# A two-layer streaming encoder on one core: small products of two chunked recurrences regrouped, and the gate after the second LayerNorm started row by row

**Profile.** How to read it: one execution, slowest core, us unless ns; L and a number is a source line. 1 busy time by engine, 2 the same in 40 slices (tenths; PEclk the granted TensorE clock), 3 DMA queues, 4 the chain that set the end, 5 groups by cost and what they waited for, 6 DMA issues and landing times.

```text
span 3804.2 us, 77146 instructions
## 1 busy us (share of the span) xinstructions
PE 3470.9 (91%) x32798; PEld 3311.5 (87%) x32798; DVE 1799.3 (47%) x2223; ACT 1116.3 (29%) x1679; POOL 1115.6 (29%) x506
## 2 busy tenths in 40 slices
PE   8998787999999999889997877888799999999979
PEld 7988676999999999889996445888789999999979
DVE  1562553675544544755412225333367444544574
ACT  2365453241112111331023335333233112111142
POOL 2332311543333333333332000000244333333323
PEclk9999898999999999999998998999999999999989
DMA  3111002211111111112211013001221111111112
GB/s 130 50 59 58 2 0 83 67 51 44 44 44 39 44 44 44 46 63 86 89 67 48 1 41 108 18 18 36 102 62 45 44 44 44 39 44 44 44 40 72
DMA packets 69648, 194.75 MB, mean 51 GB/s; under 512 B 23328, under 2 KB 24608, under 8 KB 68832
## 3 DMA queue, kind: packets, MB, share of 16 engines
q1 hardware_dynamic: 57536, 150.76, 12.6%
q10 hardware_dynamic: 11936, 41.34, 2.8%
HBM read 163.82 MB, written 28.25 MB: 50 GB/s over the span
## 4 chain that ended last, share of the span: by engine, by line
PE 82%; DVE 7%; ACT 5%; issue 4%; ACTq 0%; DMA 0%; POOL 0%; DVEq 0%; SPq 0%; POOLq 0%; PEldq 0%
PE PS L743 57%; PE PS L998 8%; PE PS L760 7%; PE PS L775 1%; PE PS L1384 1%; PE PS L1008 1%; PE PS L1474 1%; ACT XH L1739 1%; ACT Y L1740 1%; DVE XL L2353 1%; PE PS L1362 1%; PE PS L1429 1%; PE PS L1359 1%; PE PS L1344 0%; PE PS L921 0%
## 5 line engine op out<-in xcount | busy, mean ns | idle before, releaser
L743 PE MATMUL PS<-XH,WHI 128*128 128x274 f32 x4320 | 1254.7, 290 | 11.4 <-ACT RN L1611 6.3
L743 PE MATMUL PS<-XL,WHI 128*128 128x274 f32 x4320 | 1254.0, 290 | 0.0
L743 PE MATMUL PS<-XH,WLO 128*128 128x274 f32 x4320 | 1252.0, 290 | 0.0
L855 POOL TENSOR_TENSOR WHI<-RAW,EPS 128x1024 fp32r<-128x1024 f32 x234 | 454.0, 1940 | 2462.4 <-PE PS L743 1417.8
L743 PEld LDWEIGHTS PS<-XH,WHI 128*128 128x128 f32 x4320 | 817.6, 189 | 14.3 <-issue 8.0
L743 PEld LDWEIGHTS PS<-XL,WHI 128*128 128x128 f32 x4320 | 819.2, 190 | 0.0
L743 PEld LDWEIGHTS PS<-XH,WLO 128*128 128x128 f32 x4320 | 818.5, 189 | 0.0
L858 POOL TENSOR_TENSOR WLO<-RAW,WHI 128x1024 fp32r<-128x1024 f32 x234 | 605.5, 2588 | 18.4
L743 PE MATMUL PS<-HH,WHI 128*128 128x274 f32 x1280 | 372.0, 291 | 0.0
L743 PE MATMUL PS<-HH,WLO 128*128 128x274 f32 x1280 | 370.4, 289 | 0.0
L743 PE MATMUL PS<-HL,WHI 128*128 128x274 f32 x1280 | 369.4, 289 | 0.0
(11 more groups left out here) (473 smaller groups left out, 5504.5 us busy)
## 6 DMA issues: line engine op xcount, KB each, us to landing
RAW<-in_units SPq DMA_DIRECT2D x234, 512.0 KB, 3.5
c_rows<-DX ACTq DMA_DIRECT2D x14, 548.0 KB, 2.7
RKV<-c_rows SPq DMA_DIRECT2D x4, 1644.0 KB, 9.9
X<-in_x SPq DMA_DIRECT2D x8, 548.0 KB, 9.0
XR<-in_x ACTq DMA_DIRECT2D x8, 548.0 KB, 12.6
bonus_gate_rows<-BG SPq DMA_DIRECT2D x4, 1096.0 KB, 5.0
XR<-x_rows ACTq DMA_DIRECT2D x8, 548.0 KB, 7.3
CIN<-c_rows SPq DMA_DIRECT2D x34, 128.0 KB, 2.8
```

The costliest lines, as they stand in the source:

```text
L743: last = nc.tensor.matmul(PS[:, 4 * slot + b, 0:width], wt[:, ring, w], r[:, k, b * width:(b + 1) * width], start=n == 0, stop=n == 3 * nk ...
L855: nc.gpsimd.tensor_tensor(WHI[:, s, :], RAW[:, s, :], ZERO.to_broadcast([128, 1024]), ALU.add)\
```

**Old kernel.**

| what | value |
|---|---|
| time, median of 3 | 3806.56 us (3805.86 to 3807.87) |
| profiled execution | 3806.0 us, its span 3804.2 us |
| TensorE matmul busy | 3470.9 us, 91% |
| VectorE busy | 1799.3 us, 47% |
| ScalarE busy | 1116.3 us, 29% |
| GpSimd busy | 1115.6 us, 29% |
| granted TensorE clock, mean | 0.958 |
| 400 to 600 us (GDN): PE busy, granted clock | 83.6 and 86.0 of each 100 us, 0.86 and 0.93 |
| 2400 to 2600 us (RWKV): PE busy, granted clock | 81.1 and 83.9 of each 100 us, 0.93 and 0.93 |
| 1600 to 1700 us (end of layer 0): PE busy, clock | 83.6, 0.93 |
| 3600 to 3700 us (end of layer 1): PE busy, clock | 76.8, 0.90 |

**Computes.**

```python
def trunk(...):
    for i in range(DEPTH):
        ...
        x = layer_norm(ALPHA * x + mix, ln_mix_g[i], ln_mix_b[i])
        f_out, f_buf = conv_ffn(x, f_conv[i], ffn_w_up[i], ffn_conv_w[i], ffn_conv_b[i], ffn_w_down[i])
        x = layer_norm(ALPHA * x + f_out, ln_ffn_g[i], ln_ffn_b[i])
        x = x + jax.nn.sigmoid(x @ ple_w_gate[i] + ple_b_gate[i]) * (pe[i] @ ple_w_proj[i])

def gated_delta_rule(q, k, v, g, beta, s0, chunk):
    decay = jnp.exp(jnp.where(idx[:, None] >= idx[None, :], gc[..., :, None] - gc[..., None, :], -jnp.inf))
    lmat = jnp.where(idx[:, None] > idx[None, :], jnp.einsum('bhncd,bhnsd->bhncs', kb, k) * decay, 0.0)
    tmat = lax.linalg.triangular_solve(lmat + eye, ...)
    ...
        v_new = u_c - jnp.einsum('bhcd,bhde->bhce', w_c, s)
        o = jnp.einsum('bhcd,bhde->bhce', q_c, s) + jnp.einsum('bhcs,bhse->bhce', qk_c, v_new)
        s = s * jnp.exp(gl_c)[..., None, None] + jnp.einsum('bhcd,bhce->bhde', k_c, v_new)

def rwkv7_scan(r, w, k, v, a, b, s0):
        sa = jnp.einsum('bhvk,bhk->bhv', s, a_t)
        s = s * w_t[:, :, None, :] + sa[..., None] * b_t[:, :, None, :] + v_t[..., None] * k_t[:, :, None, :]
        return s, jnp.einsum('bhvk,bhk->bhv', s, r_t)
```

**Change tried.** GDN: level l2 of the inverse moves from the chunk's first half to its second, and an empty step, "behind", is put ahead of "blocks" in the first. The multiplication of A_B by a strict-triangle mask goes; the maximum that builds DB is instead taken against a tile with 1e4 at and above the diagonal, whose exponential of the negative is zero. RWKV: the transposing product of the values (16 matmuls) moves from prep2 to prep0 and its copy to prep1; the "g" product writes the bank b+3 instead of b+1; level l0's "tt" product on TensorE and its copy by ScalarE are replaced by a masking VectorE multiplication (tt1), and level l0 waits for bt instead of kt and rk. LayerNorm 2 and gate, once a layer: the gate's first unit takes row after row as it is split, the variance of the second half is issued inside unit 1, rows 4 to 7 no longer get their bias written back by ScalarE (VectorE adds it later), the zeroing of the gaps moves behind the gate, and the gate's units are made as two halves in other banks. Stage lists, tiles and bank names that only follow from this are left out below.

```diff
...
@@ -586,8 +587,8 @@
-        G_FIRST = ["decays", "diffs", "grams", "blocks", "l0", "l1", "l2"]
-        G_SECOND = ["l3", "l4", "l5", "w6", "t6", "carry1", "carry2"]
+        G_FIRST = ["decays", "diffs", "grams", "behind", "blocks", "l0", "l1"]
+        G_SECOND = ["l2", "l3", "l4", "l5", "w6", "t6", "carry1", "carry2"]
@@ -611,14 +612,17 @@
                            *[x + str(l + 1) for l in range(6) for x in LEVEL[l]], "w", "cross", "ks", "v_new", "o", "s")
-        G_DVE = ChunkStages("decayed", "diff", "lower", "below", "strict", "a0", "n0", "qk", *["n%d" % l for l in range(1, 6)],
+        G_DVE = ChunkStages("decayed", "diff", "lower", "below", "a0", "n0", "qk", *["n%d" % l for l in range(1, 6)],
                             "cross", "r", "s")
...
         G_POOL = ChunkStages("upper", "q_in")
-        C_PE = ChunkStages("vt", "l", "lt", "kg", "bg", *[x + str(l + 1) for l in range(6) for x in LEVEL[l]], "x", "u", "o", "m")
-        C_ACT = ChunkStages("px", "pi", "vt", "bt", "kt", *[x + str(l + 1) for l in range(6) for x in KEPT_OF[l]], "x", "u", "o")
-        C_DVE = ChunkStages("as", "bs", "kb", "rs", "masked", "ng0", "rb", "ak", "rk", *["n%d" % l for l in range(1, 6)], "m0", "m")
+        C_LEVEL = [("a", "g")] + LEVEL[1:]
+        C_KEPT = [("g",)] + KEPT_OF[1:]
+        C_PE = ChunkStages("vt", "l", "lt", "kg", "bg", *[x + str(l + 1) for l in range(6) for x in C_LEVEL[l]], "x", "u", "o", "m")
+        C_ACT = ChunkStages("px", "pi", "vt", "bt", "kt", *[x + str(l + 1) for l in range(6) for x in C_KEPT[l]], "x", "u", "o")
+        C_DVE = ChunkStages("as", "bs", "kb", "rs", "masked", "ng0", "rb", "tt1", "ak", "rk", *["n%d" % l for l in range(1, 6)],
+                            "m0", "m")
...
@@ -1254,13 +1258,18 @@
                 pe.wait_ge(wp_read, 16 + 16 * l)
-                pe.wait_ge(gaps_zeroed, 2 + 2 * l)
-                for m in range(2):
-                    pe.wait_ge(unit_split, m + first + 85)
-                    matmul_half(2 * m, m, 0, 8, XH, XL, 0)
-                    if m == 0:
-                        variance(2 * l + 1, 1)
-                matmul_half_rows(1, 0, 8, XH, XL, 1,
...
+                def low_row(k):
+                    if k < POOL_LOWS:
+                        pe.wait_ge(ln_low, k + 1 + POOL_LOWS * l)
+                    else:
+                        pe.wait_ge(ln_lo, 16 + k - POOL_LOWS + 1 + (32 - POOL_LOWS) * l)
...
+                pe.wait_ge(unit_split, first + 85)
+                matmul_half_rows(0, 0, 8, XH, XL, 0, low_row)
+                pe.wait_ge(unit_split, first + 86)
+                matmul_half(1, 1, 0, 8, XH, XL, 0, lambda: variance(2 * l + 1, 1))
+                matmul_half_rows(2, 0, 8, XH, XL, 1,
                                  lambda k: pe.wait_ge(ln_lo, 16 + 8 - POOL_LOWS + k + 1 + (32 - POOL_LOWS) * l)).then_inc(unit_done, 1)
@@ -1271,11 +1280,14 @@
                         gate_unit(2 * i + s)
-                        matmul_unit(s, s, 0, 8, XH, XL).then_inc(unit_done, 1)
-                gate_unit(6)
-                matmul_unit(0, 0, 0, 8, XH, XL).then_inc(unit_done, 1)
-                gate_unit(7)
-                matmul_unit(1, 1, 0, 8, XH, XL, half_done=half_done).then_inc(unit_done, 1)
+                        matmul_half(s, s, 0, 8, XH, XL, 0)
+                        matmul_half(2 + s, s, 0, 8, XH, XL, 1).then_inc(unit_done, 1)
+                for s in range(2):
+                    gate_unit(6 + s)
+                    last = matmul_half(s, s, 0, 8, XH, XL, 0)
+                    if s:
+                        last.then_inc(half_done, 1)
+                    matmul_half(2 + s, s, 0, 8, XH, XL, 1).then_inc(unit_done, 1)
@@ -1412,12 +1424,13 @@
                 level = int(name[1:]) if name[0] == "l" else 0
-                if name == "prep2":
+                if name == "prep0":
                     pe.wait_ge(c_in[p], 32 * j[0] + 32 + 32 * j[1])
...
                     c_heads(stacked(b + 3), CIN[p][:, 4:8, :], PAIR_ID).then_inc(s, 1)
+                elif name == "prep2":
                     pe.wait_ge(c_dve[p], C_DVE.at(j, "bs"))
@@ -1434,22 +1447,20 @@
                     n = N_S[p][level % 2]
-                    if level:
-                        pe.wait_ge(c_dve[p], C_DVE.at(j, "n%d" % level))
-                    else:
-                        pe.wait_ge(c_dve[p], C_DVE.at(j, "rk"))
-                        pe.wait_ge(c_act[p], C_ACT.at(j, "kt"))
-                    if 0 < level < 5:
-                        pe.wait_ge(c_act[p], C_ACT.at(j, "g%d" % level))
-                    tiled()
+                    pe.wait_ge(c_dve[p], C_DVE.at(j, "n%d" % level if level else "rb"))
                     if level < 5:
+                        pe.wait_ge(c_act[p], C_ACT.at(j, "g%d" % level if level else "bt"))
+                        tiled()
                         c_heads(stacked(b), G_S[p], n).then_inc(s, 1)
                     if level < 4:
-                        c_heads(stacked(b + 1), n, G_S[p]).then_inc(s, 1)
+                        c_heads(stacked(b + 3), n, G_S[p]).then_inc(s, 1)
+                    if level == 1:
+                        pe.wait_ge(c_act[p], C_ACT.at(j, "kt"))
+                    elif level:
+                        pe.wait_ge(c_act[p], C_ACT.at(j, "tt%d" % level))
                     if level:
-                        pe.wait_ge(c_act[p], C_ACT.at(j, "tt%d" % level))
                         tiled()
-                    c_heads(stacked(b + 2), n, TT_S[p] if level else PAIR_ID).then_inc(s, 1)
+                        c_heads(stacked(b + 2), n, TT_S[p]).then_inc(s, 1)
                 elif name == "carry1":
@@ -1736,8 +1747,10 @@
                 y, b = row_half(Y[:, k, :], h), col("ln_%s_b%d" % (("mix", "ffn")[n % 2], n // 2), k)
-                nc.scalar.activation(row_half(XH[:, k, :], h), y, ACT.Identity, bias=b)
-                nc.scalar.activation(y, y, ACT.Identity, bias=b).then_inc(ln_hi, 1)
+                last = nc.scalar.activation(row_half(XH[:, k, :], h), y, ACT.Identity, bias=b)
+                if n % 2 == 0 or k < POOL_LOWS:
+                    last = nc.scalar.activation(y, y, ACT.Identity, bias=b)
+                last.then_inc(ln_hi, 1)
...
@@ -1998,9 +2013,10 @@
                     nc.scalar.activation(PI_S[p][:, :, :], decay, ACT.Exp, scale=DECAY).then_inc(s, 1)
-                elif name == "prep2":
+                elif name == "prep1":
                     act.wait_ge(c_pe[p], C_PE.at(j, "vt"))
                     nc.scalar.activation(VT_S[p][:, :, :], stacked(4 * p + 3), ACT.Copy).then_inc(s, 1)
+                elif name == "prep2":
                     act.wait_ge(c_pe[p], C_PE.at(j, "bg"))
@@ -2009,10 +2025,10 @@
                 elif name[0] == "l":
-                    for x in KEPT_OF[int(name[1])]:
+                    for x in C_KEPT[int(name[1])]:
                         stage = x + str(int(name[1]) + 1)
                         act.wait_ge(c_pe[p], C_PE.at(j, stage))
-                        out, bank = (G_S, 4 * p + 1) if x == "g" else (TT_S, 4 * p + 2)
+                        out, bank = (G_S, 4 * p + 3) if x == "g" else (TT_S, 4 * p + 2)
                         nc.scalar.activation(out[p][:, :, :], stacked(bank), ACT.Copy).then_inc(s, 1)
@@ -2187,7 +2203,8 @@
                                         ALU.subtract)
-            nc.vector.tensor_scalar(STRICT[:, :], small("pair_upper", 64), -1.0, 1.0, ALU.mult, ALU.add)
...
+            nc.vector.tensor_scalar(ABOVE[:, :], UPPER, 1e4, None, ALU.mult)
             dve.wait_ge(norm_done, 10)
@@ -2210,7 +2227,7 @@
                     nc.vector.tensor_tensor(KOC[p][:, :], per_head(b)[:, :, 127], GC[:, here], ALU.subtract)
-                    step(nc.vector.tensor_scalar(DB[p][:, :, :], DA[p][:, :, :], 0.0, None, ALU.max))
+                    step(nc.vector.tensor_tensor(DB[p][:, :, :], DA[p][:, :, :], heads_of(ABOVE[:, :]), ALU.max))
                     nc.vector.tensor_scalar(DA[p][:, :, :], DA[p][:, :, :], 0.0, None, ALU.min).then_inc(s, 1)
@@ -2224,8 +2241,6 @@
                     dve.wait_ge(s, G_DVE.at(j, "lower"))
-                    nc.vector.tensor_tensor(A_B[p][:, :, :], A_B[p][:, :, :], pairs_of(STRICT[:, :]), ALU.mult).then_inc(s, 1)
-                    dve.wait_ge(s, G_DVE.at(j, "strict"))
                     nc.vector.tensor_tensor(A_B[p][:, :, :], A_B[p][:, :, :], pairs_of(PAIR_ID), ALU.add).then_inc(s, 1)
@@ -2350,8 +2365,12 @@
                 dve.wait_ge(ln_hi, 16 * n + 8 * h + k + 1)
-                nc.vector.tensor_tensor(row_half(XL[:, k, :], h), row_half(Y[:, k, :], h), row_half(XH[:, k, :], h),
-                                        ALU.subtract).then_inc(ln_lo, 1)
+                low_, y, high_ = row_half(XL[:, k, :], h), row_half(Y[:, k, :], h), row_half(XH[:, k, :], h)
+                if n % 2 == 0 or k < POOL_LOWS:
+                    nc.vector.tensor_tensor(low_, y, high_, ALU.subtract).then_inc(ln_lo, 1)
+                else:
```

(42 more changed lines are left out.)

**Effect.** New time over old: 0.9894, so faster.

The changed kernel takes 3764.43 us, median of 4 runs (3761.25 to 3765.81), against 3806.21 us before; the ratio is 0.9894 with a 95% interval of 0.9882 to 0.9905. It is 1.1% faster, 42 us, and the forecast of 3763 us is 1.4 us off. The shares of that gain are another matter, as the two traces show.

What follows compares the result with a forecast made beforehand. TensorE bounds the kernel, but where the change acts it waits for short VectorE and ScalarE chains. GDN 15, RWKV 16 and gate 13 sum to 44 us, so 3763 us, with 3742 to 3786 us 8 times in 10.

Steps and rivals of the forecast that it cites:

- the term of GDN: GDN: level l2 moves into TensorE's 2.87 us wait for A_B; 1.7 us a step, 15 us over 9 steps.
- its term: RWKV: 1.2 us a step, 20 us over 17 steps, of which 16 counted because of new waits on ScalarE.
- that chain: GDN's VectorE chain: dropping the strict mask shortens it by about 0.45 us, the broadcast maximum gives 0.25 back.
- the wait for KT and the dropped product: RWKV: l0 no longer waits 0.76 us for KT, a 0.47 us product leaves TensorE; about 0.75 us remains of both.
- the value product: RWKV: this product, 0.47 us, fills the 0.57 us wait of the last levels in each step.
- The gate: Gate: TensorE starts 10 us earlier, but ScalarE paces the second half; 6.5 us a layer, 13 us in two.
- The strongest way to a slower kernel: Recurrences: denser small matmuls get a lower clock, chunks wait on each other; about 60 us lost, 3822 us; slower 0.02.

**Why the time came out as forecast, and two of its terms did not.**

The forecast was 3763 us, as the sum of 15 us from GDN, 16 us from RWKV and 13 us from the gate; measured were 3764.43 us after 3806.21 us. The total holds by luck: the term of GDN was 9 us too small, and the RWKV stretch gave 9 us less than its term.

**What made the kernel faster.** Mainly the new order of GDN's steps: between the same instructions, the GDN stretch went from 272.0 to 247.9 us. With the GDN part alone in the old kernel that stretch took 246.9 us and the kernel 3772.79 us against 3800.18 us on the same chip. The LayerNorm and gate part alone took 12 us off. The RWKV stretch became 6.7 us shorter, but no run shows that this net gain comes from the RWKV work: with the GDN part alone the same stretch, its work unchanged, was 6.9 us shorter.

**GDN: the mechanism right, the size too small.** The forecast said that one level of the inverse, moved to the front of the stretch that VectorE's chain fills, would be done in the 2.87 us in which TensorE waited for the matrix A_B, for 1.7 us a step. The wait fell to 0.82 us, and the level does ride there. From VectorE's first multiplication of one step (into LM) to that of the next, a step went from 24.0 to 21.2 us, the mean of five steps each, 2.8 us less. About 1.1 us of that are matmuls that now run faster: over 461 to 581 us, five steps, TensorE was busy 102.18 us at a granted clock of 0.93; over 451 to 557 us after, also five steps, 96.53 us at 0.98, so 20.4 and 19.3 us a step. This is the profile's view of the two stretches, before and after in this order:

```profile
461.00:581.00 120.00, 102.18 (x1737) 90.42 (x1735) 60.88 (x116) 60.58 (x161) 14.71 (x10) 0.93 0.00 1
```

```profile
451.00:557.00 106.00, 96.53 (x1745) 85.29 (x1742) 59.25 (x112) 60.69 (x160) 14.73 (x10) 0.98 0.00 0
```

The matmuls behind the long wait had paid for it. These are the views of the eight products of state and K, before and after in this order:

```profile
472.35:474.30 1.95, 1.95 (x12) 1.73 (x10) 0.42 (x1) 1.20 (x5) 0.00 (x0) 0.53 0.00 0
```

```profile
462.89:463.95 1.06, 1.06 (x10) 0.96 (x8) 0.42 (x1) 1.03 (x5) 0.00 (x0) 1.00 0.00 0
```

They took 1.98 us before, at a granted clock of 0.53, for nearly all of it the lower of the two levels (1.2 GHz), and 1.16 us once the wait was short, at 1.00 (2.4 GHz). The Trainium skill, "TensorE: Matmul & The Clock Gate", section "HAM oscillation — how this bites in real kernels", describes a kernel in which the wait between two bursts of matmuls makes the next burst start at the lower clock. This trace agrees in that the clock fell behind the wait, but the first 24 matmuls of the burst, from 471.3 to 472.3 us, still had 1.00. So a wait on TensorE was worth its own length and then some, and the forecast had priced its length alone. With the strict mask put back and the new order kept, the kernel took 3764.75 us and the stretch 251.7 us: the order did it, and the dropped mask is worth 4 us of the stretch at most. The forecast of that chain (0.45 us off, 0.25 us back for the broadcast maximum) was right in kind: the maximum went from 0.42 to 0.68 us.

**RWKV: the waits right in one half, wrong in the other, and the loop's head not seen.** The forecast counted 0.75 us a step from the wait for KT and the dropped product. The wait went from 0.76 us to 0.17 us and the product of 0.47 us is gone, so this half held and was a little more, 1.06 us, or 18 us over 17 steps. The forecast also counted 0.5 us a step for the value product, which was to fill the 0.57 us wait for TT. That step failed. The last level's product waits for ScalarE's copy of the level before it. The value product used to stand right behind that wait, and now it stands ahead of the level before, not in the wait, which is still there with 0.52 us. With the product put back into its old place the kernel took 3762.5 us, no more than with the change. And the forecast did not look at how TensorE gets its instructions. At the head of the RWKV loop TensorE stood still for 3.57 us a pass before, released by nothing that the profile shows; after the change it stood for 3.12 us and, eight matmuls later, for another 2.09 us, or nearly so, at each of the six jumps back. A pass of two steps therefore stayed at about 39 us (39.1 before; 38.6 and 39.6 in two passes after), and the clock in it fell as low as 0.89.

That second stop comes from where the loop lies in TensorE's stream of instructions, not from its work. With 62 instructions added ahead of the loop, which puts it where it lay before, the changed kernel took 3735.27 us and its RWKV stretch 302.2 us instead of 326.2. With 194 instructions added to the kernel before, which puts its loop 256 instructions behind where the changed one lies, the same second stop appeared (2.52 us, after eight matmuls), the RWKV stretch grew from 332.9 to 343.7 us and the kernel took 3826.4 us, against 3806.36 us. The stops go with packets of the instruction queue, which are of 16,384 bytes (2.44 MB in 149): it moved two over the two stops, and none over a jump of the shifted loop that had no stop. The Trainium skill, "Runtime: NRT & Kernel Launch", section "Instruction fetch mechanics", says that instructions come in blocks of 16 KiB, 256 instructions, and that a taken branch waits for the fetch of its target's block where that is not in the current window of two blocks; the traces agree in the size of the packets and in the stop at the jump. With blocks of 256, 62 instructions back and 194 on give a loop the same place in its block, and the stop after eight matmuls would be the end of that block. At equal place the RWKV part is worth 30.7 us (332.9 to 302.2 us, at the old place, where the changed loop also loses every other first stop) or 17.5 us (343.7 to 326.2 us, with two stops a jump on both sides). The second is about the 18 us of the half that held; the value product's half of the term is not in it. Against the old place, the change's own place took 24 us.

Why the changed loop at the old place stops only at every other jump, with 9 packets of the instruction queue in two passes instead of 18, is not settled; that the loop is shorter by 16 matmuls a step may be the reason, but no run varied the length alone.

**The gate: right.** The forecast had TensorE start the gate right behind ScalarE's last copy of its projection PP, with four copies of 0.64 us fewer ahead of it, and 6.5 us a layer in the end. The 12.09 us of idle time ahead of the gate in layer 1 became 1.81 us; the second half then waits 2.75 us for its first split row, as it still goes through variance, root and scaling. Between the same instructions layer 0 gained 7.9 us and layer 1 5.9 us, together 13.8 us against the 13 forecast.

**The strongest way to a slower kernel** that the forecast named, denser small matmuls at a lower granted clock, didn't come: over GDN's loop the clock rose from 0.88 to 0.94, as shorter waits went with a higher clock. Over the RWKV stretch it was 0.94 before and 0.93 after, with the double stop, and 0.96 without it.

**What to carry to other kernels.**

Price a wait of TensorE by its length and by what the matmuls behind it take compared with the same matmuls elsewhere; here a GDN step gained 2.8 us, of which only 1.7 are idle time. Where a loop's body on TensorE is long, look at the idle time labelled "issue" at its head and at the packets of the instruction queue: moving the RWKV loop by 62 instructions shortened its stretch by 24 us, as much as the largest part of this change, and any edit ahead of a loop that adds or takes away instructions moves it. And when a sum comes out right, compare its terms with the distances between the same instructions in both traces before trusting the reasons.

**What the runs showed of the hardware that was not expected.**

The place of a loop's first instruction counted by itself: 194 instructions ahead of an unchanged loop lengthened its stretch by 10.8 us, and 62 ahead of the changed one shortened it by 24.0 us. The RWKV loop, of about 870 matmuls and as many weight loads a pass, was fetched anew in each pass (18 packets in two passes), except with 62 instructions ahead of it (9 in two passes). The GDN loop of about 700 matmuls in a pass of 42 us was not: the instruction queue moved 2 packets over 451 to 557 us, two and a half passes.
